# Seven block products in place of eight for 20 of the 22 gate and up pairs of a feed-forward input projection

## The chip, the cores and the metric

The kernel runs on one core of a Trainium2 chip. The metric is device time in microseconds, and lower is better. Engines: PE is TensorE, DVE is VectorE, ACT is ScalarE, POOL is GpSimd, SP is SyncE, which here only issues loads.

## The reference, cut to what matters

After several mixing layers the reference ends in a gated feed-forward layer. With `h` of 512 tokens by 1024 features (the normed `x`), weights `w_in` of 1024 by 5632 and `w_out` of 2816 by 1024:

```
a  = h @ w_in                    # gate columns 0:2816, up columns 2816:5632
ff = silu(a[:, :2816]) * a[:, 2816:]
x  = x + ff @ w_out
```

The 2816 columns are 22 tiles of 128. One gate tile and the up tile of the same columns are a pair.

## The kernel before

Every product is made in split precision. A weight unit (128 x 1024 f32, 512 KB) is loaded to one of three `raw` buffers, ACT rounds it to `cut_hi` (`cut_high`, L224) and DVE forms `cut_lo = raw - cut_hi` (`cut_low`, L229), each with two buffers. `h` is kept as `h_hi` and `h_lo` in the same way. `product` (L241 to L243) then issues three matmuls in place of one: hi by hi, hi by lo, lo by hi.

The program is a list of parts. For each engine `run` emits the parts' instructions one after the other, so an engine works in the order written, and semaphores order the engines among themselves. SP loads units in the order of the stream, each when its `raw` buffer has been cut.

`FeedForward` works through 44 units, gate and up of a pair in turn. A unit is 8 blocks of 128 x 128 weights, each multiplied with 512 tokens: 24 matmuls, summed in one PSUM bank; the 8 banks are used in turn. For each gate unit DVE multiplies the bank by the row factors of the norm (L3500, `roots_f`, a 128 x 512 tile spread over the partitions), and ACT takes the silu (L3485). For each up unit DVE multiplies the bank by `roots_f` (L3506) and by the silu (L3510), ACT rounds the result to `ff_hi` (L3489), and DVE forms `ff_lo` (L3514). POOL has no work in these 44 units. It makes the low half of the first one before (L525), and `FoldedNorm.pe` (L566) spreads the row factors between the first two units. `ffn_out` (a `Combine`) then multiplies `ff` with 22 units of `w_out` and adds to `x` (L771), and a last norm stores the output.

Two earlier stages matter for reading the rows. In the `up` stage (1085 to 1127 us) DVE forms gated products out of PSUM (L3171), POOL adds them up (L3191, both inputs in SBUF), and DVE makes `h_lo` from two SBUF inputs (L3178). In the `mem_kv` stage (1065 to 1081 us) the products have 256 moving columns.

```
            a = pe.matmul(out, left[0], right[0], start=start, stop=False)
            pe.matmul(out, left[0], right[1], start=False, stop=False)
            return a, pe.matmul(out, left[1], right[0], start=False, stop=stop)
```

## Time and profile before

| | us |
|---|---|
| median of 3 runs (lowest, highest) | 1585.82 (1581.89, 1586.67) |
| the profiled execution | 1583.73 |
| its span, first to last instruction | 1581.9 |
| PE busy | 1537.0 (97%) |
| DVE busy | 843.7 (53%) |
| ACT busy | 668.2 (42%) |
| POOL busy | 265.6 (17%) |
| chain that ended last | PE 29%, of it `ps` L241, L242 and L243 9% each |
| mean DMA rate | 95 GB/s |

An engine's busy time is the union of its instructions. The records of consecutive instructions of one engine overlap a little, so the distance from start to start is the rate, and the duration of one is its latency. The chain is followed back from the last instruction. A few matmul records are missing from the trace.

### The profile page before, as it was taken

The numbers are of one execution on the slowest core, as the hardware profiler recorded it, in microseconds if no ns is written. First come the engines' busy times: TensorE is split into PE (matmuls) and PEld (weight loads), VectorE is DVE, ScalarE is ACT, GpSimd is POOL, SyncE is SP. The second block draws the span as 40 slices with busy tenths as digits, with TensorE's granted clock in tenths as the row PEclk, the third lists the DMA queues.
The fourth block names the chain that finished last, engine by engine and source line by source line (L and its number), as shares of the span: only waits on it lengthen the run. The fifth ranks groups of instructions, "written<-read, shape, count | busy, mean of one in ns | idle before, by whom it ended". The sixth has DMA issues, their size and how long they took to land. (4 is left out here: it accounts for less than half of the span.)

```text
span 1581.9 us, 20966 instructions
## 1 busy us (share of the span) xinstructions
PE 1537.0 (97%) x7902; PEld 1272.4 (80%) x7902; DVE 843.7 (53%) x1650; ACT 668.2 (42%) x1390; POOL 265.6 (17%) x170
## 2 busy tenths in 40 slices
PE   9999999999999999998999999899999999999997
PEld 7888878888787889877888777678878888888886
DVE  4322289858734566536634477847555444444224
ACT  4222366566423377624235554653245222232122
POOL 0000044265300012200012232313312000000000
PEclk9999999999999999999999999999999999999999
DMA  5226255311321421023521211213221322322322
GB/s 215 94 94 186 94 153 154 94 54 53 119 95 67 147 87 54 28 93 107 148 96 54 80 55 59 102 41 106 94 67 42 106 93 95 106 93 95 105 94 80
DMA packets 47459, 150.21 MB, mean 95 GB/s; under 512 B 6464, under 2 KB 6848, under 8 KB 47232
## 3 DMA queue, kind: packets, MB, share of 16 engines
q1 hardware_dynamic: 41664, 136.34, 26.8%
q10 hardware_dynamic: 5696, 12.55, 2.6%
q8 instruction: 63, 1.03, 0.3%
q14 instruction: 36, 0.29, 0.1%
HBM read 128.02 MB, written 2.10 MB: 82 GB/s over the span
## 5 line engine op out<-in xcount | busy, mean ns | idle before, releaser
L224 ACT ACTIVATE cut_hi<-raw 128x1024 fp32r<-128x1024 f32 x228 | 241.5, 1059 | 559.0 <-PE ps L241 554.8
L241 PE MATMUL ps<-h_hi,cut_hi 128*128 128x512 f32 (+1 forms) x1120 | 446.7, 399 | 5.3 <-DVE cut_lo L229 2.1
L243 PE MATMUL ps<-h_hi,cut_lo 128*128 128x512 f32 (+1 forms) x1120 | 435.4, 389 | 0.0
L242 PE MATMUL ps<-h_lo,cut_hi 128*128 128x512 f32 (+1 forms) x1120 | 435.0, 388 | 0.0
L229 DVE TENSOR_TENSOR cut_lo<-raw,cut_hi 128x1024 fp32r<-128x1024 f32 x170 | 211.8, 1246 | 398.0 <-ACT cut_hi L224 398.0
L241 PEld LDWEIGHTS ps<-h_hi,cut_hi 128*128 128x128 f32 x1120 | 210.7, 188 | 56.8 <-issue 13.2
L243 PEld LDWEIGHTS ps<-h_hi,cut_lo 128*128 128x128 f32 x1120 | 210.4, 188 | 44.4
L242 PEld LDWEIGHTS ps<-h_lo,cut_hi 128*128 128x128 f32 x1120 | 210.9, 188 | 37.2
L229 POOL TENSOR_TENSOR cut_lo<-raw,cut_hi 128x1024 fp32r<-128x1024 f32 x56 | 135.4, 2418 | 467.6 <-ACT cut_hi L224 467.6
L241 PE MATMUL ps<-cut_hi,h_hi 128*128 128x512 f32 (+1 forms) x304 | 117.5, 387 | 3.4 <-DVE cut_lo L229 2.9
L243 PE MATMUL ps<-cut_hi,h_lo 128*128 128x512 f32 (+1 forms) x304 | 116.6, 384 | 0.0
L242 PE MATMUL ps<-cut_lo,h_hi 128*128 128x512 f32 (+1 forms) x304 | 116.6, 384 | 0.0
L1156 PEld LDWEIGHTS ps<-arena,scr 128*128 128x128 f32 x464 | 62.5, 191 | 11.7 <-issue 4.5
L241 PEld LDWEIGHTS ps<-cut_hi,h_hi 128*128 128x128 f32 x304 | 57.1, 188 | 16.4 <-DVE cut_lo L229 3.4
L241 PE MATMUL ps<-cut_hi,ff_hi 128*128 128x512 f32 x176 | 68.5, 389 | 0.1
L242 PE MATMUL ps<-cut_lo,ff_hi 128*128 128x512 f32 x176 | 68.5, 389 | 0.0
L243 PE MATMUL ps<-cut_hi,ff_lo 128*128 128x512 f32 x176 | 68.5, 389 | 0.0
L243 PEld LDWEIGHTS ps<-cut_hi,h_lo 128*128 128x128 f32 x304 | 57.1, 188 | 11.3
L242 PEld LDWEIGHTS ps<-cut_lo,h_hi 128*128 128x128 f32 x304 | 57.1, 188 | 10.9
L1156 PE MATMUL ps<-arena,scr 128*128 128x64 f32 x464 | 61.5, 268 | 3.5 <-DVE arena L1245 1.9
L2226 POOL TENSOR_TENSOR small<-small 128x1 f32<-128x1 f32 x4 | 2.2, 549 | 360.8 <-DVE small L2238 360.8
L1206 ACT ACTIVATE scr<-scr,small 128x256 f32<-128x256 f32 (+3 forms) x112 | 56.8, 508 | 0.0
(368 smaller groups left out, 2290.8 us busy)
## 6 DMA issues: line engine op xcount, KB each, us to landing
raw<-weights SPq DMA_DIRECT2D x228, 512.0 KB, 3.3
tiles_r<-tiles_r SPq DMA_DIRECT2D x96, 128.0 KB, 2.3
scr<-scr ACTq DMA_DIRECT2D x34, 64.0 KB, 3.5
x<-x_in SPq DMA_DIRECT2D x4, 512.0 KB, 6.1
x<-x_in ACTq DMA_DIRECT2D x1, 2048.0 KB, 9.1
q_stack<-qT_lo ACTq DMA_DIRECT2D x16, 128.0 KB, 2.3
out<-x SPq DMA_DIRECT2D x4, 512.0 KB, 2.6
consts<-tables ACTq DMA_DIRECT2D x1, 1732.0 KB, 7.9
```

What stands on the lines that cost most here:

```text
L224: act.activation(cut_hi[:, u % CUT, :], raw[:, u % RAW, :], ACT.Copy).then_inc(hi_ready, 1)
L229: eng.tensor_tensor(cut_lo[:, u % CUT, :], raw[:, u % RAW, :], cut_hi[:, u % CUT, :].bitcast(F32), ALU.subtract).then_inc(lo_ready, 1)
L241: a = pe.matmul(out, left[0], right[0], start=start, stop=False)
L242: pe.matmul(out, left[0], right[1], start=False, stop=False)
L243: return a, pe.matmul(out, left[1], right[0], start=False, stop=stop)
L1156: last = pe.matmul(ps[:, 5, m * 64:m * 64 + 64], pT(m)[:, b * P:(b + 1) * P], u["v"][b][m], start=b == 0, stop=b == nb - 1)
L1206: last = act.activation(prob(i, m), score(i, m) if whole else prob(i, m), ACT.Exp, bias=stat(NMAX, i, m), scale=1.0 if whole else -1.0, ac ...
L2226: pool.tensor_tensor(rs[:, 32 + t:33 + t], ms[:, 32 + t:33 + t], neg_half[:, 0:1], ALU.pow)\
```

## The change

`w_in` stays as it was for the first two pairs (`PLAIN`). For the other 20 (`PAIRS`), the pair's weights are a 2 by 2 block matrix: A11 and A12 are the two halves of the gate unit over the 1024 input features, A21 and A22 those of the up unit, each 128 x 512. `h` is a 2 by 2 block matrix too, of feature halves by token halves (256 tokens). The four result blocks C11, C12 (gate) and C21, C22 (up) are formed from seven products over sums of blocks, where the plain form takes eight. A product is 4 blocks of 128 x 128 by 256 tokens, by 3 for the split precision: 12 matmuls.

Four sums over `h` (`t_sums`) are made once, during the two plain pairs: POOL adds `h_hi + h_lo` back to `h_sum` (8 instructions of 128 x 512), DVE forms the four sums and their low halves (8 of 128 x 1024), ACT the high halves (4). Per pair, POOL makes four sums of weight blocks (S1, S3, S2, S4, 128 x 512, two of them in place in `raw`), ACT and DVE cut the seven left sides (128 x 512, four buffers in the place of `cut_hi` and `cut_lo`), ACT copies three products out of PSUM (128 x 256, `keep`), and DVE joins them with five additions (128 x 256, one input in PSUM). DVE multiplies the joined gate by `roots_f`, ACT takes the silu, POOL multiplies the silu by `roots_f` once more (`scale`, for the up side), DVE multiplies it with the joined up side, ACT rounds, and POOL makes `ff_lo` (`low`). Weight units come through four buffers, the fourth in the place of constants that are no longer read. The 22 units of `w_out` now stand ahead of the 40 units of the pairs in the stream, and SP issues the 40 first.

In the diff, n and m = n - 4 count products; `done` is raised by PE after each.

```diff
+PLAIN = 2
+PAIRS = NFF - PLAIN
...
+        h_sum = arena[:, 8192:12288].rearrange("p (k s) -> p k s", k=KD)
+        t_sums = [h_sum[:, 0:4, 0:256], h_sum[:, 0:4, 256:512], h_sum[:, 4:8, 256:512], h_sum[:, 4:8, 0:256]]
...
             def act(self, act):
-                for j in range(NFF + 1):
-                    if j < NFF:
-                        cut_high(act, self.u0 + 2 * j + 1)
-                        if j == 0:
-                            norm_f.keep_roots(act)
-                        act.wait_ge(self.rooted, j + 1)
-                        act.activation(silu_of[:, j % 3, :], silu_of[:, j % 3, :], ACT.Silu).then_inc(self.silu, 1)
-                        cut_high(act, self.u0 + 2 * j + 2)
-                    if j:
-                        act.wait_ge(self.prod, j)
-                        act.activation(ff[0][:, j - 1, :], prod_of[:, (j - 1) % 3, :], ACT.Copy).then_inc(self.hi, 1)
+                cut_high(act, self.u0 + 1)
+                norm_f.keep_roots(act)
+                for j in range(PLAIN):
+                    act.wait_ge(self.rooted, j + 1)
+                    act.activation(silu_of[:, j % 3, :], silu_of[:, j % 3, :], ACT.Silu).then_inc(self.silu, 1)
+                    if j == 0:
+                        cut_high(act, self.u0 + 2)
+                        self.sum_high(act, 0)
+                        self.sum_high(act, 1)
+                        cut_high(act, self.u0 + 3)
+                        self.high(act, 0)
+                        self.sum_high(act, 2)
+                        self.sum_high(act, 3)
+            def high(self, act, j):
+                act.wait_ge(self.prod, j + 1)
+                act.activation(ff[j][0], two_halves(prod_of[:, j % 3, :]), ACT.Copy).then_inc(self.hi, 1)
...
+            def sum(self, dve, i):
+                left, right = ((h_sum[:, 0:4, 256:512], h_sum[:, 0:4, 0:256]), (h_sum[:, 4:8, 256:512], t_sums[1]),
+                               (t_sums[2], t_sums[0]), (t_sums[3], t_sums[2]))[i]
+                dve.wait_ge(self.added, (4, 8, 8, 8)[i])
+                if i:
+                    dve.wait_ge(self.summed, i)
+                dve.tensor_tensor(t_sums[i], left, right, ALU.subtract).then_inc(self.summed, 1)
+            def sum_low(self, dve, i):
+                dve.wait_ge(self.t_hi_out, i + 1)
+                dve.tensor_tensor(t_lo[i][:, :, :], t_sums[i], t_hi[i][:, :, :].bitcast(F32), ALU.subtract)\
+                   .then_inc(self.t_lo_out, 1)
...
+                cut_low(dve, self.u0 + 1)
+                dve.wait_ge(norm_f.kept, 1)
+                self.root(dve, 0)
+                cut_low(dve, self.u0 + 2)
+                self.sum(dve, 0)
+                self.sum_low(dve, 0)
+                self.sum(dve, 1)
+                self.gate(dve, 0)
+                self.sum_low(dve, 1)
+                cut_low(dve, self.u0 + 3)
+                self.sum(dve, 2)
+                self.low(dve, 0)
+                self.sum(dve, 3)
+                self.sum_low(dve, 2)
+                self.root(dve, 1)
+                self.sum_low(dve, 3)
+            def pool(self, pool):
+                for k in range(KD):
+                    pool.wait_ge(norm_f.out_lo, k + 1)
+                    pool.tensor_tensor(h_sum[:, k, :], h_hi[:, k, :].bitcast(F32), h_lo[:, k, :].bitcast(F32), ALU.add)\
+                        .then_inc(self.added, 1)
...
+            A11, S1, S3, A12, S2, S4, A22 = range(7)
...
+            def before_unit(self, sp, u):
+                if u == U_OUT:
+                    for i in range(2 * PAIRS):
+                        q = i // 2
+                        if i < RAW:
+                            sp.wait_ge(lo_ready, U_OUT - RAW + i + 1)
+                        elif i >= 4:
+                            sp.wait_ge(self.lo, 7 * (q - 2) + (self.S4, self.A22)[i % 2] + 1)
+                        sp.dma_start(raw_of[i % 4], w_dram[N_UNITS + i]).then_inc(self.loaded[i % 4], 16)
...
+            def pe(self, pe):
+                pe.wait_ge(FeedForward.rooted, 2)
+                for q in range(PAIRS):
+                    a, b, c, d = self.banks(q)
+                    for p, (bank, start, stop) in enumerate(((a, True, False), (d, True, False), (c, True, False), (b, True, True),
+                                                             (a, False, True), (d, False, True), (c, False, True))):
+                        pe.wait_ge(self.lo, 7 * q + p + 1)
+                        if q >= 2 and p < 4:
+                            pe.wait_ge(*self.joins(q - 2, (self.C12, self.C12, self.C21, self.C11)[p]))
+                        if q == 1 and p == 0:
+                            pe.wait_ge(FeedForward.gates, 2)
+                        if q == 0 and p in (self.S1, self.S3, self.S2, self.A22):
+                            pe.wait_ge(FeedForward.t_lo_out, (self.S1, self.S3, self.S2, self.A22).index(p) + 1)
+                        if p == self.S2:
+                            pe.wait_ge(self.kept, 3 * q + 1)
+                        elif p == self.S4:
+                            pe.wait_ge(self.kept, 3 * q + 2)
+                        elif p == self.A22:
+                            pe.wait_ge(*self.joins(q, self.SUM_57))
+                        w = cut_half[(7 * q + p) % 4]
+                        for k in range(KD // 2):
+                            l_hi, l_lo = (v[:, k * P:(k + 1) * P] for v in w)
+                            r_hi, r_lo = self.right(p, k)
+                            for l, r, first, last in ((l_hi, r_hi, True, False), (l_hi, r_lo, False, False),
+                                                      (l_lo, r_hi, False, True)):
+                                z = pe.matmul(bank, l, r, start=start and first and k == 0,
+                                              stop=stop and last and k == KD // 2 - 1, skip_group_check=True)
+                        z.then_inc(self.done, 1)
...
+            def cut(self, act, n):
+                q, p = n // 7, n % 7
+                if p in (self.A11, self.A12, self.A22):
+                    act.wait_ge(*self.loads(q)[p == self.A22])
+                else:
+                    act.wait_ge(*self.made(q, p))
+                if n >= 4:
+                    act.wait_ge(self.done, n - 3)
+                else:
+                    act.wait_ge(FeedForward.done, 2 * PLAIN - 1 + n // 2)
+                act.activation(cut_half[n % 4][0], self.left(q, p), ACT.Copy).then_inc(self.hi, 1)
...
+            def act(self, act):
+                for n in range(self.n + 4):
+                    m = n - 4
+                    if m >= 0 and m % 7 in (self.A11, self.S1, self.S2):
+                        self.keep(act, m)
+                    if n < self.n:
+                        self.cut(act, n)
+                    elif n == self.n + 1:
+                        cut_high(act, U_OUT)
+                    if n == 3:
+                        first_ff.high(act, 1)
+                    if m % 7 == 6 and m >= 0:
+                        self.open_gate(act, m // 7)
+                    if m % 7 == 2 and m >= 7:
+                        self.high(act, m // 7 - 1)
+            def dve(self, dve):
+                for n in range(self.n + 4):
+                    m = n - 4
+                    if n < self.n:
+                        dve.wait_ge(self.hi, n + 1)
+                        half = cut_half[n % 4]
+                        dve.tensor_tensor(half[1], self.left(n // 7, n % 7), half[0].bitcast(F32), ALU.subtract)\
+                           .then_inc(self.lo, 1)
+                    elif n == self.n + 1:
+                        cut_low(dve, U_OUT)
+                    if n == 1:
+                        first_ff.gate(dve, 1)
+                    if n == 4:
+                        first_ff.low(dve, 1)
+                    if m >= 0:
+                        self.join(dve, m // 7, m % 7)
+                    if m >= 7 and m % 7 == 1:
+                        self.multiply(dve, m // 7 - 1)
...
+                if p in (self.S3, self.A12, self.S2, self.S4, self.A22):
+                    dve.wait_ge(self.done, 7 * q + p + 1)
+                if p == self.S3:
+                    dve.wait_ge(self.kept, 3 * q + 2)
+                    dve.tensor_tensor(sum_57, c, kept_5, ALU.add).then_inc(self.joined, 1)
+                elif p == self.A12:
+                    dve.tensor_tensor(gate[:, 0, :], b, kept_1, ALU.add).then_inc(self.joined, 1)
+                elif p == self.S2:
+                    dve.wait_ge(*self.joins(q, self.SUM_57))
+                    if q >= 2:
+                        dve.wait_ge(self.ff_lo, q - 1)
+                    dve.tensor_tensor(up[:, 1, :], a, sum_57, ALU.add).then_inc(self.joined, 1)
+                elif p == self.S4:
+                    dve.wait_ge(self.kept, 3 * q + 3)
+                    dve.tensor_tensor(gate[:, 1, :], d, kept_a, ALU.add).then_inc(self.joined, 1)
+                    dve.wait_ge(*self.joins(q, self.C12))
+                    dve.tensor_tensor(gate_of[:, q % 2, :], gate_of[:, q % 2, :], roots_f, ALU.mult).then_inc(self.rooted, 1)
+                elif p == self.A22:
+                    dve.tensor_tensor(up[:, 0, :], c, kept_a, ALU.add).then_inc(self.joined, 1)
+            def multiply(self, dve, q):
+                dve.wait_ge(self.scaled, q + 1)
+                dve.wait_ge(*self.joins(q, self.C21))
+                dve.tensor_tensor(up_of[:, q % 2, :], up_of[:, q % 2, :], gate_of[:, q % 2, :], ALU.mult).then_inc(self.prod, 1)
+            def pool(self, pool):
+                def first_sums(q):
+                    a11, a12, a21, a22 = self.raws(q)
+                    for load in self.loads(q):
+                        pool.wait_ge(*load)
+                    if q:
+                        pool.wait_ge(self.lo, 7 * (q - 1) + self.S1 + 1)
+                    pool.tensor_tensor(s1_sum[:, :], a21, a22, ALU.add).then_inc(self.sums_made, 1)
+                    pool.wait_ge(*self.made(q, self.S1))
+                    pool.tensor_tensor(a21, a11, a21, ALU.subtract).then_inc(self.sums_made, 1)
+                def last_sums(q):
+                    a11, a12, a21, a22 = self.raws(q)
+                    pool.wait_ge(self.lo, 7 * q + self.A11 + 1)
+                    pool.wait_ge(*self.made(q, self.S3))
+                    pool.tensor_tensor(a11, s1_sum[:, :], a11, ALU.subtract).then_inc(self.sums_made, 1)
+                    pool.wait_ge(*self.made(q, self.S2))
+                    if q:
+                        pool.wait_ge(self.lo, 7 * (q - 1) + self.S4 + 1)
+                    pool.tensor_tensor(s4_sum[:, :], a12, a11, ALU.subtract).then_inc(self.sums_made, 1)
+                def scale(q):
+                    pool.wait_ge(self.silu, q + 1)
+                    pool.tensor_tensor(gate_of[:, q % 2, :], gate_of[:, q % 2, :], roots_f, ALU.mult).then_inc(self.scaled, 1)
+                def low(q):
+                    pool.wait_ge(self.ff_hi, q + 1)
+                    pool.tensor_tensor(ff[PLAIN + q][1], two_halves(up_of[:, q % 2, :]), ff[PLAIN + q][0].bitcast(F32),
+                                       ALU.subtract).then_inc(self.ff_lo, 1)
+                first_sums(0)
+                for q in range(PAIRS):
+                    last_sums(q)
+                    if q:
+                        scale(q - 1)
+                    if q + 1 < PAIRS:
+                        first_sums(q + 1)
+                    if q:
+                        low(q - 1)
+                scale(PAIRS - 1)
+                low(PAIRS - 1)
...
+        class LastProjection(Combine):
+            first_bank = 4
+            def left(self, k, t):
+                return [v[:, t // 2, t % 2 * P:(t % 2 + 1) * P] for v in ff[k]]
+            def act(self, act):
+                cut_high(act, self.u0 + 1)
+                seven.high(act, PAIRS - 1)
+                for k in range(2, self.nk):
+                    cut_high(act, self.u0 + k)
+            def before_sums(self, dve):
+                cut_low(dve, self.u0 + 1)
+                seven.multiply(dve, PAIRS - 1)
+                for k in range(2, self.nk):
+                    cut_low(dve, self.u0 + k)
+        ffn_out = LastProjection("ffn_out", "ffn_out", None, NFF, before=GatedUnits())
```

## Rows read from the trace of the kernel before

**Rows 1.** The page: busy time and share of the span by engine.

```profile
PE 1537.0 (97%) x7902; PEld 1272.4 (80%) x7902; DVE 843.7 (53%) x1650; ACT 668.2 (42%) x1390; POOL 265.6 (17%) x170
```

**Rows 2.** Windows: length; busy PE, PEld, DVE, ACT, POOL; clock; DMA share, GB/s.

```profile
1213.30:1236.10 22.80, 22.80 (x107) 18.71 (x106) 11.88 (x16) 11.09 (x16) 0.69 (x2) 1.00 0.30 98
1236.10:1453.80 217.70, 217.70 (x962) 180.28 (x961) 100.80 (x120) 63.25 (x80) 0.00 (x0) 1.00 0.29 97
```

**Rows 3.** Timeline of PE, 256 columns: start, us, engine, line, out<-in, form.

```profile
1067.02 0.32 PE L241 MATMUL ps<-h_hi,cut_hi 128*128 128x256 f32 x1
1067.17 0.28 PE L242 MATMUL ps<-h_lo,cut_hi 128*128 128x256 f32 x1
...
1073.88 0.28 PE L243 MATMUL ps<-cut_hi,h_lo 128*128 128x256 f32 x1
...
1076.04 0.28 PE L243 MATMUL ps<-cut_hi,h_lo 128*128 128x256 f32 x1
```

**Rows 4.** Groups by form, DVE, ACT: busy us, mean ns, idle before.

```profile
L229 DVE TENSOR_TENSOR cut_lo<-raw,cut_hi 128x1024 fp32r<-128x1024 f32 x41 | 50.1, 1223 | 34.6 <-ACT cut_hi L224 34.6
L3510 DVE TENSOR_TENSOR scr<-scr 128x512 f32<-128x512 f32 x21 | 14.5, 692 | 0.7
L2662 DVE SCALAR_TENSOR_TENSOR scr<-ps,scr 128x256 f32<-128x256 f32 x4 | 1.7, 415 | 0.0
L3485 ACT ACTIVATE scr<-scr 128x512 f32<-128x512 f32 x21 | 13.3, 632 | 101.2 <-DVE scr L3500 101.2
L3489 ACT ACTIVATE ff_hi<-scr 128x512 fp32r<-128x512 f32 x21 | 12.9, 614 | 0.0
L1196 ACT ACTIVATE scr<-ps 128x256 f32<-128x256 f32 x12 | 4.6, 382 | 10.4 <-PE ps L1166 10.4
```

**Rows 5.** Timeline of DVE and POOL in the `up` stage.

```profile
1111.14 1.18 DVE L3178 SCALAR_TENSOR_TENSOR h_lo<-scr,h_hi 128x512 fp32r<-128x512 f32 x1
1112.24 0.67 DVE L3171 SCALAR_TENSOR_TENSOR arena<-arena,ps 128x512 f32<-128x512 f32 x1
1112.84 1.18 DVE L3178 SCALAR_TENSOR_TENSOR h_lo<-scr,h_hi 128x512 fp32r<-128x512 f32 x1
...
1115.65 2.31 DVE L229 TENSOR_TENSOR cut_lo<-raw,cut_hi 128x1024 fp32r<-128x1024 f32 x1
...
1110.10 6.77 POOL L3191 TENSOR_TENSOR scr<-scr,arena 128x512 f32<-128x512 f32 x4 [4.29 <-DVE arena L3171]
```

**Rows 6.** POOL's line L3191: shortest, median and longest ns.

```profile
L3191 POOL TENSOR_TENSOR scr<-scr,arena x16: 1288/1489/2298, 1093.8 to 1123.4; 128x512 f32<-128x512 f32 x16
```

**Rows 7.** Timeline of POOL at the stage's beginning, the same line.

```profile
1099.78 3.80 POOL L3191 TENSOR_TENSOR scr<-scr,arena 128x512 f32<-128x512 f32 x3
...
1103.52 2.30 POOL L3191 TENSOR_TENSOR scr<-scr,arena 128x512 f32<-128x512 f32 x1
```

**Rows 8.** DMA issues during the pairs: KB each, us to landing.

```profile
raw<-weights SPq DMA_DIRECT2D x45, 512.0 KB, 3.2
```

**Rows 9.** Timeline where the plain pairs begin: POOL, PE, DVE.

```profile
1213.67 0.55 POOL L528 TENSOR_TENSOR small<-small 128x1 f32<-128x1 f32 x1 [0.24 <-DVE small L513]
...
1219.80 0.48 PE L241 MATMUL ps<-h_hi,cut_hi 128*128 128x512 f32 x1
...
1217.92 1.22 DVE L229 TENSOR_TENSOR cut_lo<-raw,cut_hi 128x1024 fp32r<-128x1024 f32 x1
...
1223.60 1.23 DVE L229 TENSOR_TENSOR cut_lo<-raw,cut_hi 128x1024 fp32r<-128x1024 f32 x1 [2.20 <-ACT cut_hi L224]
...
1226.94 1.23 DVE L229 TENSOR_TENSOR cut_lo<-raw,cut_hi 128x1024 fp32r<-128x1024 f32 x1
```

**Rows 10.** Windows around PE's idle time before an earlier norm.

```profile
712.00:714.00 2.00, 0.00 (x0) 0.00 (x0) 2.00 (x3) 1.89 (x3) 0.00 (x0) 1.00 0.00 0
...
716.00:718.00 2.00, 2.00 (x14) 2.00 (x13) 1.38 (x4) 1.89 (x5) 0.00 (x0) 0.60 0.00 0
718.00:720.00 2.00, 2.00 (x12) 1.84 (x11) 1.41 (x2) 0.70 (x2) 0.55 (x1) 0.55 0.00 0
```

More of the change, by code:

```diff
@@ L126, in build @@
         x = sb("x", [P, NT, D], LINE)
-        scr = sb("scr", [P, 4096], LINE)
+        SCR_PLACE = take(4096, LINE)
+        scr = at("scr", [P, 4096], F32, SCR_PLACE)
         big_row = sb("big_row", [P, D], LINE)
@@ L734, in act @@
                     cut_high(act, self.u0 + k)
+            def left(self, k, t):
+                return [v[:, t * P:(t + 1) * P] for v in self.y(k)]
             def pe(self, pe):
@@ L750, in pe @@
                         ws[k] = unit(pe, self.u0 + k)
-                    a, z = product(pe, ps[:, b, :], [v[:, t * P:(t + 1) * P] for v in self.y(k)],
+                    a, z = product(pe, ps[:, b, :], self.left(k, t),
                                    [v[:, half * 512:(half + 1) * 512] for v in ws[k]], k == 0, k == self.nk - 1)
@@ L3456, in build @@
                 sem(m) for m in ("ff_done", "ff_rooted", "ff_silu", "ff_gates", "ff_prod", "ff_hi", "ff_lo"))
-            cuts = 2 * NFF
+            added, summed, t_hi_out, t_lo_out = (sem("ff_" + m) for m in ("added", "summed", "t_hi_out", "t_lo_out"))
+            cuts = 2 * PLAIN
             u0 = START["ffn_in"]
             def pe(self, pe):
-                for i in range(2 * NFF):
-                    if i == 7:
-                        pe.wait_ge(norm_f.kept, 1)
-                    if i >= 8:
-                        pe.wait_ge(self.rooted if i % 2 == 0 else self.gates, (i - 8) // 2 + 1)
+                for i in range(2 * PLAIN):
                     w = unit(pe, self.u0 + i) if i else norm_f.weights()
@@ L3469, in pe @@
                             norm_f.first_wait(pe, k)
-                        a, z = product(pe, ps[:, i % 8, :], [v[:, k * P:(k + 1) * P] for v in w],
+                        a, z = product(pe, ps[:, i, :], [v[:, k * P:(k + 1) * P] for v in w],
                                        (h_hi[:, k, :], h_lo[:, k, :]), k == 0, k == KD - 1)
@@ new lines, in pool @@
+            def pool(self, pool):
[3 more added lines that the diff above has]
+                        .then_inc(self.added, 1)
+        first_ff = FeedForward()
+        extra = CONST_PLACE + CONSTS["tri_le"][0]
+        raw_of = [raw[:, (U_OUT + i) % RAW, :] for i in range(RAW)] + [at("raw_extra", [P, UNIT], F32, extra)[:, :]]
@@ new lines, in build @@
+        s1_sum, s4_sum = at("s1_sum", [P, 512], F32, extra + 1024), at("s4_sum", [P, 512], F32, extra + 1536)
+        cut_half = [[v[:, (U_OUT + i // 2) % CUT, i % 2 * 512:(i % 2 + 1) * 512] for v in (cut_hi, cut_lo)]
+                    for i in range(2 * CUT)]
+        h_spare = at("h_spare", [P, KD, S], F32, HL_PLACE)
+        kept_1, kept_5, kept_a, sum_57 = (h_spare[:, i, 256:512] for i in range(4))
+        gate_of = scr[:, 0:1024].rearrange("p (i s) -> p i s", i=2)
+        up_of = scr[:, 1024:2048].rearrange("p (i s) -> p i s", i=2)
@@ L3517, in build @@
+        seven = SevenProducts()
+        last_read[U_OUT] = SevenProducts.done, SevenProducts.n - 2
+        last_read[U_OUT + 1] = SevenProducts.done, SevenProducts.n
         class GatedUnits(Part):
-            nk, out_lo = NFF, FeedForward.lo
+            made, nk, out_lo = PLAIN, NFF, SevenProducts.ff_lo
             def wait_bank(self, pe, b):
-                i = max(i for i in range(2 * NFF) if i % 8 == b)
-                pe.wait_ge(FeedForward.rooted if i % 2 == 0 else FeedForward.gates, i // 2 + 1)
@@ L3526, in build, with left @@
-        ffn_out = Combine("ffn_out", "ffn_out", lambda k: (ff[0][:, k, :], ff[1][:, k, :]), NFF, before=GatedUnits())
-        ffn_out.first_bank = 4
-        run(turn_o, up, out_m, norm_q, first_query, memory, norm_f, FeedForward(),
+                if b == 4:
+                    pe.wait_ge(FeedForward.lo, PLAIN)
+                pe.wait_ge(*seven.joins(PAIRS - 2 if b >= 4 else PAIRS - 1,
+                                        (seven.C12, seven.C11, seven.C21, seven.C12)[b % 4]))
+        class LastProjection(Combine):
+            first_bank = 4
+            def left(self, k, t):
+                return [v[:, t // 2, t % 2 * P:(t % 2 + 1) * P] for v in ff[k]]
[9 more added lines that the diff above has]
+                    cut_low(dve, self.u0 + k)
@@ L3529, in build @@
+        ffn_out = LastProjection("ffn_out", "ffn_out", None, NFF, before=GatedUnits())
+        run(turn_o, up, out_m, norm_q, first_query, memory, norm_f, first_ff, seven,
             ffn_out, RowNorm("final_b", EPS_B, ffn_out, 32, store=True))
```

111 lines of the change are left out of this document (83 added, 28 removed).

## The prediction

> **What bounds the kernel now.** I read the page first: PE is busy 97% of the span, the others half or less [rows 1]. Then the windows of the changed stage: the 20 pairs take 217.7 us with PE busy throughout, DVE 100.8 us, ACT 63.3 us, and POOL does nothing [rows 2]. These are 20 x 48 = 960 matmuls, so one takes 217.7 / 960 = 0.2268 us and a pair 10.88 us. Nothing but PE's rate sets the stage.
>
> **PE's part.** A pair becomes 7 x 12 = 84 matmuls of 256 columns. That shape runs at (1076.04 - 1073.88) / 18 = 0.120 us from start to start [rows 3]. It is more than half of 0.2268: the fixed part of a matmul is paid 84 times in place of 48. So a pair costs PE 10.08 us, 0.80 us less, and 20 pairs 16.1 us less, not the eighth that the product count suggests. PE also meets up to four waits per product. A matmul behind a wait took 0.15 us in place of 0.12 [rows 3]: 0 to 0.035 us per product, 0 to 4.9 us in all. Where PE runs behind, waits were met long before, and I take 0.
>
> **The other engines, each alone, per pair.** DVE: 9 instructions with both inputs in SBUF (seven low halves, the roots, the multiply), 0.69 us long and 0.60 apart, since records overlap by 0.08 (1111.14 + 1.18 = 1112.32 against 1112.24) [rows 4, 5]; and 5 joins with a PSUM input, 0.415 long, 0.34 apart [rows 4]: 5.4 + 1.7 = 7.1 us. ACT: 7 x 0.61 + 3 x 0.38 + 0.63 + 0.61 = 6.7 us [rows 4]. POOL: six of 128 x 512 at 1.25 apart (three in 3.80 us, one alone 1.29) [rows 6, 7]: 7.5 us. DMA: the same 1 MB per pair, landing 3.2 us after issue [rows 8]; loads wait for cuts two pairs back and have over 4 us to spare. SP issues the 40 loads ahead of those of `w_out`, whose first is released by pair 18: hidden. All of it is under 10.08 us: engine by engine the change is free.
>
> **POOL and DVE together.** This is where I part from that count. POOL was idle in this stage; now it works all through it, and with it DVE's work with two SBUF inputs. In the `up` stage the trace shows what the two do to each other. POOL's additions ran 1.25 us apart at first, but the one at 1103.52, beside a 128 x 1024 low cut, took 2.30 [rows 7]. DVE's L3171, which reads PSUM, stayed at 0.67 us beside POOL [rows 5]. DVE's L3178, two SBUF inputs, took 1.18 us where 0.69 is usual, and one such instruction and one of POOL took turns at 1112.84 - 1111.14 = 1.70 us, 0.45 over POOL's own 1.25; four of POOL's took 6.77 us; and the cut of 1.22 us took 2.31 [rows 4, 5]. They do not run side by side. So a pair needs turns for 6 x 1.25 + 9 x 0.45 = 11.55 us, over PE's 10.08 and over the 10.88 of before.
>
> The Trainium skill ("SBUF — State Buffer", section "Who interferes with whom") says the same of a DVE instruction with two SBUF inputs against a GpSimd one that reads SBUF, and that the one which starts first has their shared port for its whole instruction. The trace agrees with the blocking (1.18 us for 0.69).
>
> The floor of 11.55 is reached only if one of the two always has its turn, and the order written leaves gaps. I follow one pair from the end of its first low half (L0 = 0), with 0.05 us per handoff. A blocked DVE instruction ends 0.55 after POOL's, a blocked POOL one 1.15 after DVE's (1.70 in sum [rows 5]; the split is my choice).
> - POOL S2 1.36; DVE L1 1.91; POOL S4 3.06; DVE L2 3.61, join 3.95, roots 4.60; ACT silu 5.28.
> - Now POOL's scale 6.64. ACT copies and cuts, 6.24; DVE L4, behind the scale, 7.19; POOL S1 of the next pair 8.34; DVE L5 8.89; POOL S3 10.04; DVE multiply, queued behind L5, 10.59.
> - ACT rounds, 11.25, and only then cuts the next pair's first block, 11.86 (it stands behind in ACT's order). POOL's low 12.61 has the turn, so the next L0 ends at 13.16.
>
> A pair thus takes 13.2 us. I take this value over the floor, since every arrow in it is an order or a wait in the code. PE's seven products of 1.44 us fit between, with gaps under 1 us. Both ends are kept: 11.55 below, 14.2 above if each of some ten handoffs costs 0.1 us more. Pair 0 lacks the scale, multiply, rounding and low half of a predecessor: 10.1 us. After the last L0, ACT still cuts and DVE lowers the first unit of `w_out` (128 x 1024) before PE goes on: 14.0 us. Sum: 10.1 + 18 x 13.2 + 14.0 = 261.7 us against 217.7: +44.0.
>
> **The start.** POOL adds `h_sum` from 1214.2 on, eight times 1.25, in turns with two low cuts that cost it 1 us each: done at 1226.4. The cuts of 1217.92 and 1223.60 [rows 9] end up to 1.1 us later; PE needs them at 1219.8 and 1225.3 and loses little. But the third, done at 1228.2 before, now stands behind the first two sums of `h`, their low halves, the gate of pair one, and POOL's S1 and S3: sum 1227.5, ACT 1228.5, low half 1230.8 (behind S1), sum 1233.1 (behind S3), gate 1234.4, low half 1235.5, cut 1236.8. PE wants it at 1219.8 + 2 x 5.44 = 1230.7 and stands idle for 6 us; without the turns it would be 2.8 us. Two more sums with their low halves, `ff`'s low half, the roots and L0 (6.5 us) keep the first product until 1243.3. After more than 2 us without matmuls the granted clock was 0.60 and 0.55, the lower level of 1.2 GHz, over two windows of 2 us [rows 10]; so fourth unit and first product come 0.7 us later: 1244.0. Before, pair 2 began at 1236.1: +7.9 us (4.4 with neither turns nor clock; 10 if the DVE order waits more).
>
> **Sum.** +44.0 + 7.9 = +51.9 us on the profiled execution of 1583.73 us (span 1581.9): 1635.6. The median of the runs is 2.1 us higher: 1637.7, and I say 1637.
>
> **Rivals.**
> - A, the turns are packed better: arbitration lets DVE slip in while POOL waits for silu, and the cycle is 11.9. For it: the floor of 11.55, and POOL waits 2.3 us for the silu in my schedule. Against: ACT's and DVE's fixed order. 10.1 + 18 x 11.9 + 12.7 = 237.0, +19.3 + 7.9: 1613.
> - B, PE stays the bound (the other side): POOL and DVE keep out of each other's way, because each has slack and four cut buffers let the cuts run three products ahead. For it: three engines under 10.08 us each. Against: every row with both at two SBUF inputs. It decides once the pair's cycle is under 10.08. 20 x 0.80 = 16.1 won, 4.4 lost at the start: 1574.
> - C, as B, with the full price of waits and of the start: -16.1 + 4.9 + 7.9 = -3.3: 1583, no change.
> - D, PE's gaps let its clock fall for the whole stage: matmuls of 0.24 us, 20.2 us per pair, some +195 us: 1780. Against: the trace shows the fall after 2 us without matmuls [rows 10], and my gaps are under 1 us.
> - E, the two never overlap, not even in their fixed parts: a pair needs whole records, 6 x 1.29 + 9 x 0.69 = 13.9 us. For it: the 2.31 us of the cut. Against: turns of 1.70 us where whole records are 1.29 + 0.69 = 1.98 [rows 5, 6]. 10.1 + 18 x 13.9 + 14.7 = 275.0, +57.3 + 7.9: 1651. It is the page's rule taken to the letter.
>
> **How the numbers follow.** My forecast 0.54, own range 1625 to 1656 (cycle 12.5 to 14.2); A 0.20; B 0.10; C 0.03; D 0.03; E 0.10, inside my range. The range 1607 to 1656 takes in A and leaves out B, C, D and little more. About 0.3% (5 us) is what a measurement of this kernel can tell from no change: faster 0.10 (B), same 0.03 (C), slower 0.87.
>
> **What would show it.** In the 20 pairs: PE busy share near 77%, waiting for low halves; matmuls 0.120 apart within a product; DVE's 128 x 512 low cuts at a mean well over 0.69 us (0.9 to 1.2) while the joins stay at 0.42; POOL's at 1.4 to 1.7 us, POOL busy over 9 us per pair; pairs 13 us apart. In the plain pairs: an idle time of about 6 us ahead of the fourth unit. I am wrong if the low cuts stay at 0.69 us, or PE shows no waits for them; then B holds. If they are long but pairs are under 12.3 us apart, A holds.

## The result and the profile after

| | before | changed kernel |
|---|---|---|
| median of 4 runs (lowest, highest), us | 1584.78 (1581.89, 1586.67) | 1632.22 (1630.33, 1633.58) |
| the profiled execution, us | 1583.73 | 1632.51 |
| its span, us | 1581.9 | 1630.7 |

The ratio is 1.0302 [1.0287, 1.0317]: the change costs 47 us. The prediction said 1637, slower, with a range of 1607 to 1656.

The page of the changed kernel, busy time by engine, against [rows 1]:

```profile
PE 1552.7 (95%) x8622; PEld 1301.9 (80%) x8622; DVE 995.5 (61%) x1818; ACT 726.2 (45%) x1554; POOL 454.9 (28%) x298
```

No engine is near full but PE, and PE is less full than before. The windows of the changed stage (columns as in [rows 2]): start, 20 pairs, and one pair in the middle.

```profile
1213.30:1244.37 31.07, 26.16 (x108) 20.91 (x107) 24.35 (x26) 15.40 (x22) 18.95 (x14) 0.89 0.24 85
1244.37:1502.87 258.50, 230.93 (x1682) 208.09 (x1680) 240.90 (x278) 116.42 (x238) 168.57 (x115) 1.00 0.24 80
1300.00:1313.24 13.24, 11.71 (x85) 10.45 (x85) 12.37 (x15) 5.83 (x13) 8.81 (x7) 1.00 0.24 80
```

The pairs take 258.50 us where they took 217.70 [rows 2]: +40.8. The start takes 31.07 us in place of 22.80: +8.3. Together that is the +49 of the profiled executions. In the pairs DVE is busy 93% of the time (240.90 of 258.50). PE's share reads 89%, but the record of a 256-column matmul is 0.28 us long and the next starts 0.12 us later, so its tail covers some 0.16 us of each pause. By the rate, PE works 20 x 10.08 = 201.6 of 258.5 us, 78%.

Why DVE is so busy shows in its groups and POOL's within the pairs (busy us, mean ns, idle before), against [rows 4, 6]:

```profile
L3728 DVE TENSOR_TENSOR cut_lo<-raw,cut_hi 128x512 fp32r<-128x512 f32 x79 | 82.8, 1050 | 15.5 <-ACT cut_hi L3685 15.5
L3728 DVE TENSOR_TENSOR cut_lo<-s_sum,cut_hi 128x512 fp32r<-128x512 f32 x39 | 64.3, 1650 | 0.5 <-ACT cut_hi L3685 0.5
L3768 DVE TENSOR_TENSOR scr<-scr 128x512 f32<-128x512 f32 x19 | 32.6, 1714 | 0.0
L3761 DVE TENSOR_TENSOR scr<-scr 128x512 f32<-128x512 f32 x19 | 13.1, 691 | 0.7
L3756 DVE TENSOR_TENSOR scr<-ps,h_spare 128x256 f32<-128x256 f32 x20 | 8.2, 411 | 0.0
...
L3790 POOL TENSOR_TENSOR s_sum<-raw 128x512 f32<-128x512 f32 x20 | 32.0, 1599 | 1.6
L3786 POOL TENSOR_TENSOR raw<-s_sum,raw 128x512 f32<-128x512 f32 x19 | 24.6, 1295 | 15.3 <-DVE cut_lo L3728 15.3
L3778 POOL TENSOR_TENSOR s_sum<-raw_extra 128x512 f32<-128x512 f32 x10 | 17.4, 1737 | 0.0
```

The low cuts (L3728) and the multiply (L3768) have two SBUF inputs and take 1.05 to 1.71 us on average, where 0.69 is their own time. The joins (L3756), with one input in PSUM, stay at 0.41 us. So do the roots (L3761, 0.69), because POOL then waits for the silu.

The cycle of one pair, DVE and then POOL (timeline), with the one PE wait of over 0.3 us in it:

```profile
1303.21 0.68 DVE L3728 TENSOR_TENSOR cut_lo<-raw,cut_hi 128x512 fp32r<-128x512 f32 x1
...
1304.50 1.37 DVE L3728 TENSOR_TENSOR cut_lo<-raw,cut_hi 128x512 fp32r<-128x512 f32 x1 [0.28 <-ACT cut_hi L3685]
...
1306.13 1.66 DVE L3728 TENSOR_TENSOR cut_lo<-s_sum,cut_hi 128x512 fp32r<-128x512 f32 x1
...
1312.04 1.09 DVE L3728 TENSOR_TENSOR cut_lo<-raw,cut_hi 128x512 fp32r<-128x512 f32 x1 [0.55 <-ACT cut_hi L3685]
1313.05 1.77 DVE L3728 TENSOR_TENSOR cut_lo<-s_sum,cut_hi 128x512 fp32r<-128x512 f32 x1
1314.75 1.77 DVE L3768 TENSOR_TENSOR scr<-scr 128x512 f32<-128x512 f32 x1
1316.44 0.68 DVE L3728 TENSOR_TENSOR cut_lo<-raw_extra,cut_hi 128x512 fp32r<-128x512 f32 x1
...
1317.73 1.36 DVE L3728 TENSOR_TENSOR cut_lo<-raw,cut_hi 128x512 fp32r<-128x512 f32 x1 [0.28 <-ACT cut_hi L3685]
...
1304.03 1.30 POOL L3798 TENSOR_TENSOR ff_lo<-scr,ff_hi 128x512 fp32r<-128x512 f32 x1 [1.29 <-ACT ff_hi L3704]
1305.95 1.29 POOL L3786 TENSOR_TENSOR raw<-s_sum,raw 128x512 f32<-128x512 f32 x1 [0.63 <-DVE cut_lo L3728]
1307.32 1.61 POOL L3790 TENSOR_TENSOR s_sum<-raw 128x512 f32<-128x512 f32 x1
1311.29 1.29 POOL L3794 TENSOR_TENSOR scr<-scr 128x512 f32<-128x512 f32 x1 [2.35 <-ACT scr L3700]
1312.54 1.74 POOL L3778 TENSOR_TENSOR s_sum<-raw 128x512 f32<-128x512 f32 x1
1314.35 1.62 POOL L3780 TENSOR_TENSOR raw<-raw 128x512 f32<-128x512 f32 x1
...
1304.37 0.36 PE L3670 MATMUL ps<-t_hi,cut_hi 128*128 128x256 f32 x1 [1.03 <-DVE h_spare L3749]
```

The rows at 1303.21 and 1316.44 are the last low cuts (A22) of two pairs, 13.23 us apart; the first low cut of this pair, L0, is the row at 1304.50, and that of the next pair the row at 1317.73, 13.23 us later too. From 1311.29 to 1316.44 the two engines take strict turns: scale, cut, S1, cut, S3, multiply. DVE's two instructions at 1313.05 and 1314.75 are 1.70 us apart, the turn of [rows 5]. The DVE record of 1.77 us holds the time in which it is blocked.

The start, DVE, POOL, PE, against [rows 9]:

```profile
1223.75 1.45 DVE L232 TENSOR_TENSOR cut_lo<-raw,cut_hi 128x1024 fp32r<-128x1024 f32 x1 [2.20 <-ACT cut_hi L227]
1225.12 2.31 DVE L3531 TENSOR_TENSOR arena<-arena 128x1024 f32<-128x1024 f32 x1
...
1234.76 1.21 DVE L232 TENSOR_TENSOR cut_lo<-raw,cut_hi 128x1024 fp32r<-128x1024 f32 x1
...
1214.29 12.06 POOL L3576 TENSOR_TENSOR arena<-h_hi,h_lo 128x512 f32<-128x512 f32 x8
...
1236.02 0.79 PE L244 MATMUL ps<-h_hi,cut_hi 128*128 128x512 f32 x1 [4.92 <-DVE cut_lo L232]
```

The low cut of the fourth unit, 1226.94 before [rows 9], now starts at 1234.76, and PE stands idle for 4.92 us. The fourth unit then takes 8.35 us (1236.02 to 1244.37) where 24 matmuls at 0.2268 are 5.44. Behind the idle time the granted clock is 0.50, the level of 1.2 GHz (windows, as in [rows 10]):

```profile
1236.10:1238.00 1.90, 1.90 (x5) 1.51 (x6) 1.90 (x3) 0.86 (x1) 0.00 (x0) 0.50 0.51 162
...
1240.00:1242.00 2.00, 2.00 (x6) 1.58 (x5) 1.91 (x3) 1.39 (x3) 0.00 (x0) 0.51 0.00 0
1242.00:1244.00 2.00, 2.00 (x10) 1.62 (x10) 1.09 (x2) 0.28 (x1) 1.43 (x1) 1.00 0.00 0
```

### The profile page after: what moved, and what is told of

The parts are those of the page before. It is cut to its first block and busy times, and to the rows that moved or that the text cites. A ratio compares the mean times of both kernels' runs of the same rounds, so it can differ in the third digit from the quotient of the medians.

```text
span 1630.7 us, 23208 instructions
## 1 busy us (share of the span) xinstructions
PE 1552.7 (95%) x8622; PEld 1301.9 (80%) x8622; DVE 995.5 (61%) x1818; ACT 726.2 (45%) x1554; POOL 454.9 (28%) x298
## 5 line engine op out<-in xcount | busy, mean ns | idle before, releaser
L232 DVE TENSOR_TENSOR cut_lo<-raw,cut_hi 128x1024 fp32r<-128x1024 f32 x130 | 163.3, 1256 | 364.6 <-ACT cut_hi L227 364.6
L244 PE MATMUL ps<-h_hi,cut_hi 128*128 128x512 f32 (+1 forms) x800 | 323.5, 404 | 10.9 <-DVE cut_lo L232 7.0
L246 PE MATMUL ps<-h_hi,cut_lo 128*128 128x512 f32 (+1 forms) x800 | 312.0, 390 | 0.0
L245 PE MATMUL ps<-h_lo,cut_hi 128*128 128x512 f32 (+1 forms) x800 | 311.5, 389 | 0.0
L232 POOL TENSOR_TENSOR cut_lo<-raw,cut_hi 128x1024 fp32r<-128x1024 f32 x56 | 135.4, 2417 | 467.5 <-ACT cut_hi L227 467.5
L3670 PE MATMUL ps<-t_hi,cut_hi 128*128 128x256 f32 x320 | 97.3, 304 | 27.5 <-DVE h_spare L3749 17.8
L3728 DVE TENSOR_TENSOR cut_lo<-raw,cut_hi 128x512 fp32r<-128x512 f32 x80 | 83.5, 1046 | 15.6 <-ACT cut_hi L3685 15.5
L3670 PE MATMUL ps<-t_lo,cut_hi 128*128 128x256 f32 x320 | 90.3, 282 | 0.0
L3670 PE MATMUL ps<-t_hi,cut_lo 128*128 128x256 f32 x320 | 90.1, 282 | 0.0
L3670 PE MATMUL ps<-h_hi,cut_hi 128*128 128x256 f32 x240 | 73.5, 306 | 0.0
L3670 PE MATMUL ps<-h_lo,cut_hi 128*128 128x256 f32 x240 | 67.8, 282 | 0.0
L3670 PE MATMUL ps<-h_hi,cut_lo 128*128 128x256 f32 x240 | 67.6, 282 | 0.0
```

Of the source, the lines that this page charges most:

```text
L232: eng.tensor_tensor(cut_lo[:, u % CUT, :], raw[:, u % RAW, :], cut_hi[:, u % CUT, :].bitcast(F32), ALU.subtract).then_inc(lo_ready, 1)
L3670: z = pe.matmul(bank, l, r, start=start and first and k == 0, stop=stop and last and k == KD // 2 - 1, skip_group_check=True)
L3728: dve.tensor_tensor(half[1], self.left(n // 7, n % 7), half[0].bitcast(F32), ALU.subtract)\
```

## The experiments

Theory T (turns): POOL reading SBUF and DVE with two SBUF inputs exclude each other. Rival O (order): the chain of waits through ACT, DVE and POOL makes the 13.2 us by itself. The kernel before was run again beside each group of experiments, and the ratios are against those runs. A pair's time is the distance of L0 ends, except in the first and the last pair. The changed stage begins up to 1.8 us earlier or later in its trace from one execution to another, so where places of two kernels are compared, I count from the first low cut behind the norm (L232 at 1218.03 here, 1217.92 before [rows 9]): "a" is the first product, "b" the start of the second projection.

| | median us | ratio to before | pair us | a | b |
|---|---|---|---|---|---|
| before | 1584.78 | | 10.88 | | 235.9 |
| changed | 1632.22 | 1.0302 [1.0287, 1.0317] | 13.23 | 26.3 | 284.8 |
| e1_small_pool | 1574.31 | 0.9928 [0.9914, 0.9943] | 10.08 | | |
| e7_write_only | 1573.96 | 0.9928 [0.9913, 0.9943] | 10.08 | 23.7 | 225.4 |
| e2_on_dve | 1611.89 | 1.0164 [1.0149, 1.0179] | 12.09 | | |
| e3_fold | 1605.53 | 1.0126 [1.0111, 1.0141] | 11.75 | | |
| e4_psum | 1577.34 | 0.9944 [0.9928, 0.9961] | 10.14 | 24.4 | 228.0 |
| e6_early_cut | 1630.79 | 1.0297 [1.0280, 1.0314] | 13.24 | 23.5 | 283.7 |
| e9_start_write_only | 1632.20 | 1.0300 [1.0284, 1.0315] | 13.23 | 23.8 | 283.3 |
| e5_plain3 | 1575.93 | 0.9942 [0.9927, 0.9957] | 10.13 | 29.8 | 225.5 |
| e8_plain3_slots | 1573.65 | 0.9931 [0.9918, 0.9943] | 10.13 | 29.3 | 224.9 |

**POOL's work made small.**

```diff
-pool.tensor_tensor(s1_sum[:, :], a21, a22, ALU.add)
+pool.tensor_tensor(s1_sum[:, 0:8], a21[:, 0:8], a22[:, 0:8], ALU.add)
```

and so for S3, S2, S4 and the scale; `low` becomes a memset.

> The changed kernel with POOL's work in the pairs made tiny, every order and wait kept: the four weight sums and the scale of the silu run over 8 of 512 columns, and ff_lo is set to zero by a memset that reads nothing (the work left out is these sums, this scale and these low halves). Turns theory (POOL instructions and DVE instructions with two SBUF inputs exclude each other, and this sets the pair's 13.2 us): DVE's 128x512 low cuts fall back to 0.69 us, a pair takes PE's 10.08 us, 20 x 10.08 = 201.6 against 217.7, the start costs some 6.5 us: about 1575 us. Rival, order theory (the fixed order on DVE and ACT and the many waits set the pair, whoever holds a port): PE still waits for low halves, pairs stay over 12.5 us apart: about 1620 us or more.

All waits and orders stayed, and the pair fell to PE's own 10.08 us. So orders and waits alone do not make the 13.2 us. But POOL's instructions are short here (203 ns for 128 x 8), and this run does not tell whether they cost by blocking DVE or by their own length in the chain. An estimate speaks against the length: with the same orders and waits, starts 1.25 us apart on POOL, 0.60 and 0.34 on DVE, 0.52 and 0.26 on ACT, 1.44 us per product on PE, 0.05 per handoff, and nothing excluded, a pair comes to PE's 10.08 us; with exclusion (1.25 + 0.45 per exchange) to 13.5.

**POOL writes, but reads nothing.** The six instructions become memsets of full size to the same places.

```diff
-pool.tensor_tensor(s1_sum[:, :], a21, a22, ALU.add)
+pool.memset(s1_sum[:, :], 0.0)
```

> The changed kernel with POOL's six instructions of each pair replaced by writes of zeros of the same size to the same places: POOL still works in every pair and writes the same bytes, but reads nothing. Theory (turns: DVE with two SBUF inputs and POOL reading SBUF exclude each other): DVE's 128x512 low cuts back to 0.69 us, pairs PE-bound at 10.1 us, time 1573 to 1578. Rival (any instruction of POOL on SBUF slows DVE, or the semaphores of a third engine in the chain do it): low cuts stay near 1.0 us, pairs over 11 us apart, time 1600 or more.

Groups of e7_write_only, pairs:

```profile
L3728 DVE TENSOR_TENSOR cut_lo<-s_sum,cut_hi 128x512 fp32r<-128x512 f32 x40 | 27.7, 692 | 23.1 <-ACT cut_hi L3685 23.1
L3768 DVE TENSOR_TENSOR scr<-scr 128x512 f32<-128x512 f32 x20 | 13.7, 684 | 0.0
...
L3778 POOL MEMSET s_sum<- 128x512 f32 x20 | 10.5, 526 | 2.3 <-DMA raw<-weights 2.3
```

One low cut with two memsets beside it (timeline of e7_write_only):

```profile
1306.74 0.69 DVE L3728 TENSOR_TENSOR cut_lo<-raw,cut_hi 128x512 fp32r<-128x512 f32 x1 [0.55 <-ACT cut_hi L3685]
...
1306.45 0.53 POOL L3778 MEMSET s_sum<- 128x512 f32 x1
1307.03 0.53 POOL L3780 MEMSET raw_extra<- 128x512 f32 x1
```

DVE's 1650 and 1714 ns are 692 and 684 again, with POOL still writing 128 x 512 six times per pair. POOL's instructions are shorter here too (526 ns), so this is not the same load; but where they run at the same time as a low cut, as above, they cost DVE nothing at all. It is the reading that excludes. The Trainium skill ("SBUF — State Buffer", section "Who interferes with whom") sets a DVE instruction with two SBUF inputs against only such GpSimd instructions as read SBUF. This run agrees: 692 ns beside memsets, 1650 beside additions.

**The same work, all on DVE.**

```diff
+if n % 7 == 0 and n < self.n:
+    self.last_sums(dve, n // 7)
+if n % 7 == 4 and 7 <= n < self.n:
+    self.scale(dve, n // 7 - 1)
```

and so for the other four instructions; POOL has none.

> All six POOL instructions of a pair given to DVE, at full size, so nothing is left out and POOL rests in the pairs. Turns theory: no blocking is left; DVE has 15 x 0.60 + 5 x 0.34 = 10.7 us per pair and is the bound, with gaps 11.2 us; 20 x 11.2 = 224 against 217.7, the start costs 8 us: about 1600 us, 30 faster than the changed kernel though DVE does 50% more. Order theory: DVE's queue is longer, every step behind it later: no faster than the changed kernel, 1632 us or more.

The low cuts are back at 0.68 to 0.69 us, and the pair takes 12.09 us: 1.1 less than with POOL's help, 0.9 more than expected (1611.89 in place of 1600 us). DVE works through nearly the whole window (220.63 of 238.62 us busy) and waits 0.8 us per pair for ACT's cuts, and where an instruction of its own must have ended before the next, starts are some 0.1 us further apart (1309.90 to 1310.62 in place of 0.60). So POOL's six instructions did less than nothing for DVE: they took more of its time than DVE needs to do them.

**One POOL instruction fewer.** The row factors of the up side go to the last addition of the layer (DVE multiplies as it adds), and the scale goes.

```diff
-dve.tensor_tensor(xv, ps[:, b, :], xv, ALU.add)
+dve.scalar_tensor_tensor(xv, ps[:, b, :], rs[:, t:t + 1], xv, ALU.mult, ALU.add)
```

> POOL's scale taken away: the row factor of the up side is applied as a per-row factor in the last addition to x (same output), the plain pairs do the same. POOL has five instructions per pair. Turns theory: the turns fall to 5 x 1.25 + 9 x 0.45 = 10.3 us and the followed chain, with the next pair's sums moved up beside the roots, to 11.4 us; 226 against 217.7 for the pairs, start 7.5: about 1600 us. Order theory: one handoff (POOL between silu and multiply) less on a chain that DVE's and ACT's order holds anyway: a gain of at most 1.3 us per pair, 1606 us or more.

Pairs of 11.75 us, 1.5 less than with the scale and 0.35 over what was expected; the multiply, 1714 ns in the changed kernel, takes 679. With five POOL instructions DVE and POOL still need more than PE, so the kernel stays slower than before. The run does not tell the two theories apart: 1605.53 us is nearer to the 1606 at which rival O began than to the 1600 of theory T.

**Operands in PSUM.** As e3_fold, and the joined gate and up sides are kept in the free upper halves of the PSUM banks. The roots, the multiply and `ff_lo`, now DVE's, then have one input in PSUM.

```diff
+i = 4 * ((q + 1) % 2)
+return ps[:, i:i + 2, 256:512], ps[:, i + 2:i + 4, 256:512]
...
+if n % 7 == 0 and n >= 14:
+    self.low(dve, n // 7 - 2)
```

> As e3_fold, and the joined gate and up sides lie in free halves of the PSUM banks that their products left, so the roots, the multiply and the low half of ff (now on DVE) have one SBUF input each. Same number of DVE and POOL instructions in sum. Turns theory: only 7 of DVE's and 4 of POOL's exclude each other, 4 x 1.25 + 7 x 0.45 = 8.15 us, DVE itself has 10 x 0.60 + 5 x 0.34 = 7.7 us: the pair becomes PE-bound at 10.1 to 10.4 us; 204 against 217.7, start 7.5: about 1579 us, faster than before the change. Order theory: DVE has one instruction more than in e3_fold and the same waits: no faster than e3_fold.

The window of e4_psum's 20 pairs, and two of DVE's groups in the middle of them:

```profile
1243.65:1447.20 203.55, 203.25 (x1682) 202.43 (x1680) 189.23 (x297) 117.24 (x238) 119.22 (x78) 1.00 0.30 102
```

```profile
L3736 DVE TENSOR_TENSOR cut_lo<-s_sum,cut_hi 128x512 fp32r<-128x512 f32 x34 | 30.0, 883 | 0.0
L3776 DVE TENSOR_TENSOR ps<-ps,scr 128x512 f32<-128x512 f32 x17 | 11.8, 692 | 0.0
```

That an input in PSUM frees DVE shows in one pair (timeline): the multiply by `roots_f` (L3769) takes 0.70 us in the midst of POOL's S1.

```profile
1307.63 0.70 DVE L3769 TENSOR_TENSOR ps<-ps,scr 128x512 f32<-128x512 f32 x1
...
1306.66 1.74 POOL L3785 TENSOR_TENSOR s_sum<-raw_extra 128x512 f32<-128x512 f32 x1
```

PE is the bound again, at 203.55 us for the pairs against 217.70 [rows 2]. The turns are still there (883 ns), but four of POOL's against seven of DVE's, 4 x 1.25 + 7 x 0.45 = 8.2 us, fit under 10.08. The pairs win 0.7 us each of the 0.8 that seven products promise, and the kernel is 0.6% faster than the one before, with an interval that leaves out 1. How much of the step from e3_fold is due to PSUM is not shown, since POOL lost an instruction (`ff_lo`) too: by the same count, all ten of DVE's with two SBUF inputs would have come to 4 x 1.25 + 10 x 0.45 = 9.5 us, also under 10.08.

**The start: the late cut first.** ACT's and DVE's cut of the fourth unit stand ahead of the low half of the first sum.

```diff
                 self.sum(dve, 0)
+                cut_low(dve, self.u0 + 3)
                 self.sum_low(dve, 0)
...
-                cut_low(dve, self.u0 + 3)
```

> The changed kernel with one edit of order: cut of the fourth plain unit ahead of the low half of the first sum of h (both ACT's and DVE's). Theory (what delays the first product is DVE's whole work ahead of it, in turns with POOL, not the late cut): PE's idle time of 4.9 us ahead of the fourth unit goes, the same idle time appears ahead of the first product, which starts at 1243.5 to 1244.5 against 1244.4; time 1631 to 1633. Rival (the late cut itself is the loss): first product at 1239.5, time 1627.

```profile
1239.89 0.55 PE L3670 MATMUL ps<-h_hi,cut_hi 128*128 128x256 f32 x1 [5.00 <-DVE cut_lo L3728]
```

The idle time moved as it was (4.92 us to 5.00 us) to the first product, as the theory said. But the rival has a part: "a" fell by 2.8 us, to 23.5, so the first product was earlier than the theory's 1243.5 to 1244.5. The time gained 1.4 us, within the intervals, and 1.1 us in the trace ("b"). The first product's matmuls started 0.21 us apart in place of 0.12, which took back 1.3 us; PE's waits show none more in that pair, and in the next it waited the longer for DVE (1.03 us at 1261.63). What fits "b" is when DVE has done with the start's work, and that is 1.1 us earlier (L0's end, 23.4 against 24.5).

**The start: POOL's additions of h write only.**

```diff
-pool.tensor_tensor(h_sum[:, k, :], h_hi[:, k, :].bitcast(F32), h_lo[:, k, :].bitcast(F32), ALU.add)
+pool.memset(h_sum[:, k, :], 0.0)
```

> The changed kernel with POOL's eight additions that rebuild h (h_sum) replaced by writes of zeros of the same size: what is left out is the sum itself. Everything else, the six instructions of each pair too, stays. It tells how much of the start's cost (first product at 1244.4, 8.3 us later than pair 2 began before) is POOL's reading beside DVE. Theory (turns cost the start 2.5 to 3 us; the rest is DVE's own work): the low cut and the first sum beside the writes take 1.23 us in place of 1.45 and 2.31, idle time ahead of the fourth unit 2.5 to 3.5 us in place of 4.9, first product at 1242 to 1243, pairs unchanged at 13.24, time 1630 to 1631. Rival (the start is DVE's order alone, turns cost nothing): stall 4.9, first product 1244.4, time 1632.

```profile
1225.04 1.23 DVE L232 TENSOR_TENSOR cut_lo<-raw,cut_hi 128x1024 fp32r<-128x1024 f32 x1 [2.20 <-ACT cut_hi L227]
1226.18 1.22 DVE L3531 TENSOR_TENSOR arena<-arena 128x1024 f32<-128x1024 f32 x1
...
1232.51 2.29 DVE L3535 TENSOR_TENSOR t_lo<-arena,t_hi 128x1024 fp32r<-128x1024 f32 x1
```

The cut is 1.23 us long where it was 1.45, the sum 1.22 where it was 2.31; the low half of the second sum now meets POOL's S1 and takes 2.29. PE's idle time is 3.6 us, a little over the range given; "a" is 2.5 us less, and "b" 1.5 (L0's end: 1.4). Of the 2.5 us, 1.3 are idle time and 1.2 the fourth unit, which takes 7.19 us in place of 8.35: the granted clock was 0.50 from 1237 to 1239 and 1.00 again at 1240. The median is that of the changed kernel, the rival's 1632 and not the 1630 to 1631 expected: 1.5 us is less than it can tell. So the additions of `h` by turns are 2.5 us of the start's 8.3. How the rest divides between other turns, the clock and DVE's own work stays open: in e7_write_only, where these additions read and POOL's S1 and S3 do not, "a" is 2.6 us less too, and no run left out both.

**Three plain pairs.** From e4_psum: `PLAIN = 3`, so PE has 10.9 us more of cover, each cut ahead of the sums, and a left-side buffer of its own for the first product.

```diff
-PLAIN = 2
+PLAIN = 3
...
+return cut_half[(n + 3) % 4] if n else first_half
```

> e4_psum with three plain pairs in place of two (19 pairs as seven products), the same eight instructions over sums of h spread over the longer cover, each plain cut ahead of them, and a buffer of its own for the first left side. In e4_psum the first product began at 1243.65 with PE idle for 4.5 us in the plain pairs. The third plain pair ends at 1236.1 + 10.9 = 1247.0 if PE is never held up. Theory (start is a matter of DVE's work against PE's cover): first product at 1247 to 1248.5, 19 pairs of 10.14, so the second projection starts 1247.5 + 192.7 + 0.6 = 1440.8 against 1447.2 in e4_psum, and the time is 1577.3 - 6 = 1571 (1569 to 1573). Rival (the start's stall is a fixed cost of the handover from one kind of product to the other): the stall moves with it, first product at 1254, and the time is 1577.

PE's idle time in the plain pairs is gone, and the first product starts at 1247.72, as expected. The second projection started at 1443.40, 2.6 us after the 1440.8 expected, and the time, 1575.93, is nearer to the rival's 1577 than to 1571 (the profiled execution, 1573.24, was the fastest of the four). But the rival's place for the loss is wrong; the row of ACT ahead of the second projection shows the right one:

```profile
1440.93 1.06 ACT L227 ACTIVATE cut_hi<-raw 128x1024 fp32r<-128x1024 f32 x1 [1.72 <-DMA raw<-weights]
```

With 19 pairs the raw buffer of the first unit of `w_out` was the last pair's, and its load came late.

**Other buffers for the same loads.**

```diff
-raw_of = [raw[:, (U_OUT + i) % RAW, :] for i in range(RAW)] + [at("raw_extra", [P, UNIT], F32, extra)[:, :]]
+raw_of = [at("raw_extra", [P, UNIT], F32, extra)[:, :]] + [raw[:, (U_OUT + i) % RAW, :] for i in (2, 0, 1)]
```

> e5_plain3 with the four raw buffers assigned in another order. In e5_plain3 the first unit of w_out got the buffer that the last pair's gate unit used last, its load was issued late and landed at 1440.93, and ACT's cut and DVE's low half behind it made PE wait 3 us before the second projection (1443.40 where 1247.72 + 19 x 10.13 = 1440.2 was due). Here that buffer is free one pair earlier. Theory: the second projection starts 0.5 to 1 us behind the last product, at 1441; time 1575.9 - 2.5 = 1573.4 (1572 to 1574.5). Rival (the wait is hidden by work of the second projection, or by ACT's order): 1576, as e5_plain3.

1573.65 us, as the theory said, the lowest time of all and 0.7% below the kernel before; but its interval overlaps e5_plain3's, the second projection starts at 1442.74 and not at 1441, and "b" is only 0.65 us less. The load is no longer late, but two up units now are: POOL's S1 of the first pair starts at 1245.47, 6.5 us later than in e5_plain3, and S1 of the last pair waits 0.98 us for its load. The low cuts of S1 in the first two pairs end 10.86 us apart (9.77 in e5_plain3), those in the last two 10.69 (10.12). Two or three plain pairs (e4_psum, e8_plain3_slots) differ by 3.1 us in "b".

## Why the prediction was right

**The mechanism and its size.** The low cuts' mean was to be 0.9 to 1.2 us and is 1.05 from raw and 1.65 from the sums; the joins stay at 0.41; POOL's are at 1.29 to 1.74, 168.57 / 20 = 8.4 us busy per pair. The ends of the low cuts in the pair that I followed were predicted at 0, 1.91, 3.61, 5.2, 7.19, 8.89, 11.2 and the next at 13.16; they are 0, 1.93, 3.62, 5.28, 7.26, 8.96, 11.26 and 13.24. The split of a turn, called a choice, holds as well: L1 ends 0.55 us behind POOL's S2, and S4 ends 1.14 behind L1. That the exclusion is the cause is shown by e7, where POOL works on without reading (its instructions are shorter too), by the DVE rows of e4 and e7 that lie beside POOL's, and by e1 with the estimate beside it. Rival B would have been right with POOL not reading: e7's 1573.96 is B's 1574, of -16.1 us in the pairs and +5.5 at the start (B took +4.4). Rival C's price of waits was not paid there. POOL's busy time of over 9 us per pair was a miss.

**Whole records or turns** (rival E, 13.9 us per pair, 1651). Two blocked DVE records of 1.77 us start 1.70 apart. The Trainium skill ("SBUF — State Buffer", section "SBUF: two separate sides") has the port held for the whole instruction; what is paid in the pairs is 1.25 + 0.45 per exchange, less than the records' 1.29 + 0.69, so the fixed parts overlap.

**Terms that were mis-sized**, in us:

| term | predicted | measured |
|---|---|---|
| first pair, L0 to L0 | 10.1 | 10.4 |
| 18 pairs | 237.6 | 238.2 |
| last L0 to the second projection | 14.0 | 11.8 |
| start | 7.9 | 8.3 |
| first product behind the first L0 | 0 | 1.9 |

Measured, 10.4 + 238.2 + 11.8 - 1.9 = 258.5, less 217.7 is 40.8; with the start it is +49.1 where +51.9 was said. The terms' differences are +0.3, +0.6, -2.2, +0.4 and -1.9. The last pair was wrong by an oversight: behind it POOL has no S1 and S3 of a next pair, so DVE's last instructions meet no one.

```profile
1498.27 0.68 DVE L3728 TENSOR_TENSOR cut_lo<-s_sum,cut_hi 128x512 fp32r<-128x512 f32 x1
1498.87 0.68 DVE L3768 TENSOR_TENSOR scr<-scr 128x512 f32<-128x512 f32 x1
```

In the start, PE's idle time was said to be 6 us and is 4.9; but the clock stayed at 0.50 from there to 1242, longer than the rows of before let me assume [rows 10]: the fourth unit took 2.9 us longer for it (8.35 in place of 5.44), where I had the first product come 0.7 later. PE ended the fourth unit only at 1244.4, when L0 had been ready since 1242.5. So the sum of the start came out right by luck, by two errors of opposite sign, and 1.9 us of the pairs' chain was hidden behind it.

**What was read wrongly beforehand.** "PE busy share near 77%": the windows say 89%, since records overlap the pauses. Only the rate gives 78%. The matmul behind a pause was priced at 0.15 us in place of 0.12 [rows 3]; in the pairs the next one starts 0.19 to 0.22 us behind it, but only where PE had waited anyway. PE's gaps were said to be under 1 us; the longest wait shown is 1.03. Since records overlap the pauses, the waits of PE add up to 27.5 us in the pairs, where it loses 56.9 (258.5 - 201.6):

```profile
PE ps L3670 <- DVE h_spare L3749: 17.8, 18, 1.0
PE ps L3670 <- DVE cut_lo L3728: 9.7, 37, 0.5
```

**What stays open.** Rival A's packing was not seen: no arbitration freed the pair from its written order. Whether another order with all six instructions on POOL comes nearer to the floor of 11.55 was not tried.
